# Two memory units moved from the GLU gate and the second branch into the output projection of a hybrid decoder layer

## What was changed

Memory unit `m7` moves from behind the GLU into `wb`, and all later ones move up behind it: `m7` and `m8` stand in `wb`, none behind it, and `m9` to `m15` stand behind `wo0`, `wo2`, ..., `wo12`. ACT and DVE move their splits to fit.

```diff
-M_FIRST, M_LAST = 2, 5
+M_FIRST, M_LAST = 2, 6
-STREAM += [("glu", WIDE)] + [("m", SPLIT)] * 2 + ([("wb", WIDE)] * 2 + [("m", SPLIT)]) * (SB // 2) + [("m", SPLIT)]
+STREAM += [("glu", WIDE), ("m", SPLIT)] + ([("wb", WIDE)] * 2 + [("m", SPLIT)]) * (SB // 2) + [("wo", WIDE), ("m", SPLIT)]
 for _ in range(M_LAST):
     STREAM += [("wo", WIDE)] * 2 + [("m", SPLIT)]
-STREAM += ([("wo", WIDE)] * (KD - 2 * M_LAST)
+STREAM += ([("wo", WIDE)] * (KD - 2 * M_LAST - 1)
...
             memory_unit(6)
-            memory_unit(7)
...
                 if k % 2 == 1:
-                    memory_unit(8 + k // 2)
-            memory_unit(10)
+                    memory_unit(7 + k // 2)
...
-                side={1: [lambda: memory_unit(11)], 3: [lambda: memory_unit(12)], 5: [lambda: memory_unit(13)],
-                      7: [lambda: memory_unit(14), mem_norms], 9: [lambda: memory_unit(15)]})
+                side={0: [lambda: memory_unit(9)], 2: [lambda: memory_unit(10)], 4: [lambda: memory_unit(11)], 6: [lambda: memory_unit(12)],
+                      8: [lambda: memory_unit(13)], 10: [lambda: memory_unit(14), mem_norms], 12: [lambda: memory_unit(15)]})
...
             split_memory(6)
-            split_memory(7)
...
             mult(y[:, :, :], gel[:, :, :], y_in[:, :, :]).then_inc(sem("glu_done"), 1)
+            split_memory(7)
             split_memory(8)
             split_memory(9)
-            split_memory(10)
...
                 plus(part(sig_b, j), part(sig_a, j), part(sig_b, j)).then_inc(sem("merged"), 1)
+            split_memory(10)
             split_memory(11)
```

More of the change, by code:

```diff
@@ L1697, in _ @@
                                      bias=col("b_glu", j)).then_inc(sem("glu_sig"), 1)
-            for k in range(8, 12):
+            for k in range(7, 12):
                 split_memory(k)
```

## The computation

```python
u = rms_norm(x, norm_mix)
q, k, v, qi, ki, wi, s_in, g_a, g_b = split(u @ w_in)
y_a = sparse_attention(q, k, v, qi, ki, wi, rel_bias)
g = gelu(s5(s_in)); y_b = g * sigmoid(g @ w_glu + b_glu)          # "glu"
z = sigmoid(g_a) * (y_a @ w_branch_a) + sigmoid(g_b) * (y_b @ w_branch_b)   # "wa", "wb"
x = x + z @ w_out                                                  # "wo"
x = x + cross_attention(rms_norm(x), rms_norm(mem), w_q, w_kv, w_o)  # "cq", "m" (w_kv), "co"
x = x + conv_ffn(rms_norm(x), w_up, conv_w, conv_b, w_down)        # "up", "down"
return rms_norm(x, norm_final)
```

## Where the time went without the edit

| | |
|---|---|
| time, median of 3 runs | 835.61 us (835.19 to 835.75) |
| profiled execution, its own time | 841.86 us |
| its span, slowest core (core 0) | 840.1 us, 1.8 us less than its time |
| spans of the 8 cores | 831.0 to 840.1 us |
| PE, DVE, ACT, POOL busy (core 0) | 89%, 35%, 17%, 25% |
| DMA, mean of the span (core 0) | 306 GB/s, 257.21 MB |

### One profiled run, no edit

The page is one execution under the profiler, slowest core; times in us unless marked ns, Lnnn a source line. Parts: engine busy times, 40 slices in busy tenths (PEclk is TensorE's granted clock), DMA queues, the critical chain, the costliest instruction groups (busy, mean ns, idle before and its releaser), DMA issues.

```text
span 840.1 us, 19816 instructions; the slowest of 8 cores (831.0 to 840.1 us)
## 1 busy us (share of the span) xinstructions
PE 744.1 (89%) x9052; PEld 419.1 (50%) x9052; DVE 291.2 (35%) x484; ACT 141.9 (17%) x250; POOL 206.6 (25%) x300
## 2 busy tenths in 40 slices
PE   5999999999799889999976999999999996666664
PEld 4877888688678789644362333333333351111110
DVE  6963436776475665501111204040404042000001
ACT  6821212321133215110101101000000000000001
POOL 0987988853205000000000003030303031000000
PEclk9999999999899988888877999999999999999999
DMA  8948878669999879999996999999999999999994
GB/s 258 322 157 222 279 254 272 238 233 323 332 335 334 306 245 316 332 342 336 339 335 230 325 339 335 342 339 336 334 345 338 336 336 341 344 330 337 343 337 168
DMA packets 42116, 257.21 MB, mean 306 GB/s; under 512 B 4816, under 2 KB 4816, under 8 KB 14256
## 3 DMA queue, kind: packets, MB, share of 16 engines
q1 hardware_dynamic: 39888, 250.84, 88.3%
q10 hardware_dynamic: 2144, 5.10, 2.4%
HBM read 254.61 MB, written 1.18 MB: 304 GB/s over the span
## 4 chain that ended last, share of the span: by engine, by line
PE 42%; DMA 20%; DVE 2%; issue 1%; ACT 0%; DVEq 0%; ACTq 0%
PE bank L386 42%; DMA s_area<-wstream 12%; DMA ring<-wstream 8%; PE bank L423 0%; DVE s_area L898 0%; DVE ring_parts L933 0%; DVE score L1174 0%; DVE x_area_parts L1182 0%; DVE late L898 0%; DVE s_rows L904 0%; ACT L1484 0%; DVE queries L1418 0%; DVE late L1474 0%; ACT queries L1716 0%; DVE acc L898 0%
## 5 line engine op out<-in xcount | busy, mean ns | idle before, releaser
L1775 POOL TENSOR_TENSOR relu<-queries,par 128x1024 f32<-128x1024 f32 (+1 forms) x6 | 16.2, 2704 | 393.2 <-DVE queries L908 393.2
L1775 POOL TENSOR_TENSOR s_area<-s_area 128x512 f32<-128x512 f32 (+9 forms) x106 | 95.2, 898 | 33.6 <-ACT s_area L1487 25.9
L386 PE MATMUL bank<-ring,acc 128*32 128x512 f32 (+1 forms) x984 | 101.6, 551 | 1.3 <-DMA ring<-wstream 0.9
L386 PE MATMUL bank<-window,ring 128*64 128x66 f32 x2816 | 92.8, 226 | 6.7 <-issue 6.7
L386 PEld LDWEIGHTS bank<-window,ring 128*64 128x64 f32 x2816 | 87.1, 140 | 20.8 <-issue 19.7
L386 PE MATMUL bank<-x_area_parts,ring_parts 128*128 128x256 f32 (+1 forms) x352 | 83.2, 351 | 3.5 <-DVE ring_parts L933 2.9
L386 PE MATMUL bank<-ring_parts,x_area_parts 128*128 128x512 f32 x224 | 69.0, 416 | 10.0 <-DVE late_parts L993 10.0
L386 PE MATMUL bank<-s_area,acc 128*32 128x512 f32 (+1 forms) x648 | 67.1, 561 | 0.0
L386 PEld LDWEIGHTS bank<-x_area_parts,ring_parts 128*128 128x128 f32 x352 | 56.4, 202 | 19.1 <-issue 6.5
L933 DVE TENSOR_TENSOR ring_parts<-ring,ring_parts 128x1024 fp32r<-128x1024 f32 (+2 forms) x40 | 44.4, 1119 | 59.5 <-ACT ring_parts L1487 59.2
L386 PEld LDWEIGHTS bank<-ring,acc 128*32 128x32 f32 x984 | 31.3, 110 | 63.9 <-issue 56.9
(11 more groups left out here) (264 smaller groups left out, 909.1 us busy)
## 6 DMA issues: line engine op xcount, KB each, us to landing
ring<-wstream SPq DMA_DIRECT2D x110, 1024.0 KB, 15.8
s_area<-wstream SPq DMA_DIRECT2D x49, 1024.0 KB, 24.9
late<-wstream SPq DMA_DIRECT2D x24, 1024.0 KB, 20.4
x_area<-wstream SPq DMA_DIRECT2D x23, 1024.0 KB, 20.1
ring<-wstream SPq DMA_DIRECT2D x24, 512.0 KB, 11.6
keys_area<-wstream SPq DMA_DIRECT2D x11, 1024.0 KB, 23.8
late<-xt SPq DMA_DIRECT2D x16, 256.0 KB, 15.5
ring<-wstream SPq DMA_DIRECT2D x8, 336.0 KB, 10.3
```

The lines of the kernel that those rows point to most:

```text
L386: return nc.tensor.matmul(out_, lhs, rhs, start=start, stop=stop)
L1775: return nc.gpsimd.tensor_tensor(out_, a, b, op)
```

## On the chip

The kernel needs nearly the same time, 0.38% less.

The changed kernel takes 832.7 us (median) against 835.8 us for the kernel before on the same chip: ratio 0.9962, 95% interval 0.9950 to 0.9973, so 2.3 to 4.2 us faster, 3.2 by the ratio itself. One of its six runs, 849.1 us, was slowed on two cores of one die; the ratio leaves it out, and the median of the other five is 832.2 us. In a second comparison the ratio was 0.9953 (0.9924 to 0.9982). The forecast was 3.7 us faster, 831.9 us. The size is right. One step of the working is wrong, and the end of the kernel is now mostly set by other cores than before.

What follows compares the result with a forecast made beforehand. Loads after the weight queue's restart at 305 us were taken to set the end: 18.5 us of earlier loads less a 14.8 us later restart gains 3.7, so 835.6 - 3.7 = 831.9 us; range 830.1 to 836.1, forecast's own 830.1 to 833.7.

Steps and rivals of the forecast that it cites:

- The stall at 300 us: Core 7's DMA queue nearly stands still from 300 to 312 us, as memt waits for m3: 7.9 us of transfer missing.
- the rule for its price: Sum from restart to restart: 6 MiB loaded earlier, 18.5 us, less a restart 14.77 us later, gains 3.7 us.
- the wait for m3: In SP's row, load memt waits for m3's end at 304.99; 2.5 MiB instead of 0.5 now stand ahead.
- The new stall at m5: m9's load waits for m5's end at 319.76; the queue empties again for a moment, shorter than the old stall.
- the bounds of 1.9 and 5.5: Range of the gain in us if the two restarts differ as 5.9 and 4.1 us to landing do.
- PE's work stays the same: On PE: 16 memory units and the same matmuls, nothing added or removed; only fillers move.
- the fillers at cost 0: Moving memory units from behind the GLU and wb3 into wb and wo makes PE wait nowhere: cost 0.
- The margins to DVE: PE's slack over DVE: 1.3 us for the gate product ahead of wb0, 1.1 us for the merge ahead of wo0.
- The cover that the forecast named last: Queue length in the cross-attention hides slots coming free some 8 us later; some 17 us of slack on core 7.
- the common kind: Cores like core 7, whose end is set by the loads after 305 us; cores 2 to 6 look the same.
- the rival "no change": Slowest core is bound by PE's late arrival in the cross-attention, so time stays 835.6 us; chance 0.25.
- The rule on a whole die: Skill's rule: a current limit takes a whole die to 13/16 clock under dense matmuls; then time stays 835.6 us.

Runs made afterwards that it cites:

- old PE order with new loads: Kernel before, PE order kept; memory units loaded 1.5 instead of 2.5 places ahead, memt issued behind wb0's load: ratio 0.9964 to before.
- m7 moved alone: Kernel before with only m7 moved into wb; two units stay between wb3 and wo0, six in wo; load order follows: ratio 0.9961 to before.
- m10 moved alone: Kernel before with m10 moved behind wo0 and later units to wo2, wo4 to wo10; m7 stays behind the GLU: ratio 0.9997 to before.
- The runs with less PE work: Low-part products left out of m9 to m14, ratios to before: kernel before 0.9991, changed kernel 0.9935, old PE order with new loads 0.9908.
- memt behind glu: Kernel before with one line changed, load memt issued behind the GLU's load instead of ahead of it: ratios 0.9958 and, second run, 0.9951.
- memt back: Changed kernel with one line changed, load memt issued right behind the GLU's load again: ratio 0.9999 to before.
- loads further: Changed kernel with memory units loaded 0.5 places ahead and memt issued behind wb1's load: ratio 0.9970 to before.

## Afterwards

### Why the prediction was right, and where it was not

**The stall at 300 us and the rule for its price: right, shown.** The gain goes by the bytes that stand ahead of the wait for m3. In order of bytes, half a MiB less, the same, half a MiB more, 1 MiB and 2 MiB more gave +1.6, 0.0, -1.8, -2.6 and -4.2 us at full clock, where 3.09 us per MiB gives +1.5, 0, -1.5, -3.1 and, with the new wait taken off, -3.7. Where half a MiB more stands ahead of the wait for m5 (old PE order with new loads, m7 moved alone), the queue lasts by the same working to 320.1 us, just past m5's end: 6.5 MiB are loaded by then that the kernel before had at 304.99 + 20.1 = 325.1, a gain of 5.0 us; measured -5.0 and -5.3. PE's order had no part in it: m10 moved alone gave nothing, and the new load order gave -5.0 with the old PE order.

**The new stall at m5: right in place, too large in size.** The sum took the queue to be empty at m5's end on every core, as at m3's before. In the profiled execution a gap with no packet in flight, at 315 to 325 us, is on three of eight cores, 0.6 to 1.4 us long. So 3.7 was if anything on the low side for a core at full clock: 4.2 measured, 3.3 to 5.2 with its noise, within the bounds of 1.9 and 5.5.

**"PE's work stays the same", the fillers at cost 0: this step failed.** The margins to DVE held, 1.3 and 2.1 us. But PE takes 100.0 to 104.4 us from m3's end to wo15's end in the changed kernel, against 97.8 to 99.2 before on cores at full clock, some 3 us more. The forecast named two covers and asked what PE waits for on other engines; it did not ask what the fillers did for PE itself, though the trace of before shows such pauses (below). Of the 3 us the traces show the pauses in m7 and wb3, 0.3 to 1.5 and 0.7 to 2.3 us. The cover that the forecast named last, the long queue in the cross-attention, hid this on cores at full clock. What the 3 us cost at low clock is not separated: the old PE order with the new loads, without the pauses, gained 1.9 us there, the changed kernel 0.8, and the two overlap by their noise.

**Which core ends last: right before, not after.** In the kernel before the slowest core was at full clock in 24 of 26 timed runs of the second comparison and 23 of 28 on the chip of the first experiments, but only in 7 of 17 on the chip of the run with m7 moved alone. On the first two chips a low clock cost next to nothing: the low-clock cores ended with the others, 831.0 against 830.3 and 834.4 against 834.1 us (on the third it was 837.0 against 834.1). So the stall was worth taking away. Core 7, which the forecast took for the common kind, was itself a core at low clock (0.950). In the changed kernel the slowest was a core at low clock in 4 of 6 of the second comparison, and in all 5 of the first. Those cores gained only 0.8 us, not distinguishable from nothing, which is the rival "no change" at work on a part of the cores: PE is late in the cross-attention, and bytes that are already loaded don't help. The runs with less PE work show it: -4.2 instead of -0.8 us on these cores. The forecast took the slowest core to be of one kind, before and after, and its gain for that kind was if anything too small; the slowest core after the change is of the other kind and gave a part back. That the time came out within a microsecond of the forecast is in part luck.

**The rule on a whole die: not seen in this execution.** The cores of the changed kernel's profile stand in pairs: 0, 1 and 4, 5 at 0.94 to 0.95, 2, 3 and 6, 7 at 0.98 to 0.99. So the Trainium skill's rule (TensorE: Matmul & The Clock Gate, Part 1) of a limit that takes a whole die did not hold in this execution; only its level, 0.81, agrees. In the profile of the second run with memt behind glu all four cores of one die were at 0.81 from about 440 us on, as the rule has it.

**What stays open.** At low clock, memt moved alone ended as early as at full clock (827.3 and 827.8 us), while the old PE order with new loads ended 3.9 us later (829.2 and 825.3). PE's order to wo15 is the same in both; no core at low clock fell into the profile of the second, so what holds it there was not read.

### What to carry to other kernels

Where one engine issues all loads in order, price each wait in its row by the bytes that stand ahead of it, and look at that row before touching the compute order: here one line gave what a move of seven units gave. Before a filler is moved, ask what it did for its own engine as well as for the others. When a stall that all cores share is gone, the slowest core is another one: look up what bounds it before the next step.

### What the runs showed of the hardware that was not expected

PE seems to wait for its own instructions. In the packet records a 16 KB packet of the instruction queue ends on core 7 at 328.62 and 335.61 us, and PE's pauses end at 330.04 and 337.06, 1.4 us behind each; on core 2 it is 338.67 and 340.07. Over all 15 pauses of that profile it is 1.1 to 1.6 us. Between the two pauses stand 6 + 6 + 64 + 52 = 128 matmuls in the rows above. The pauses come at the same two places in four profiles with one memory unit ahead of wb (the changed kernel, memt back, loads further, m7 alone): 62 of the 64 that 32 cores have. With two units ahead of wb there are few, and all in wb3: none above 0.2 us on any core with the new loads, two of 0.6 us in the second run with memt behind glu, two of 0.5 and 0.8 us with m10 moved alone, and in the kernel before one, on core 4; its PE timeline:

```profile
335.97 1.15 PE L386 MATMUL bank<-y,late 128*64 128x66 f32 x30 [1.09 <-issue]
```

The kernel before has more of them earlier, in the runs of `window` matmuls from 213 to 272 us, which have the form of those of wb: three to five of 0.3 to 4.2 us on each of its eight cores (1.76 us on core 7 ahead of 265.86), and each ends 1.0 to 1.6 us behind such a packet. So what a run of these matmuls costs PE could be read before the change.

Nothing in the engine rows names this: it reads "issue". That the instruction packet is what PE waited for is argued from these times, not shown by an experiment on the packets. A wb unit issues 64 matmuls and 64 weight loads in 2 us, a memory unit 18 matmuls in 3 us; that a memory unit ahead of wb gives the packets time would fit, and was tried only by moving the units.
